# Moving some projection evictions from VectorE to ScalarE in an attention layer

**Trace summary.** How to read it: one execution, slowest core, us unless ns; L and a number is a source line. 1 busy time by engine, 2 the same in 40 slices (tenths; PEclk the granted TensorE clock), 3 DMA queues, 4 the chain that set the end, 5 groups by cost and what they waited for, 6 DMA issues and landing times.

```text
span 3095.2 us, 77627 instructions; the slowest of 8 cores (3086.2 to 3095.2 us)
## 1 busy us (share of the span) xinstructions
PE 2816.1 (91%) x30672; PEld 1758.9 (57%) x30672; DVE 1258.8 (41%) x2378; ACT 2385.1 (77%) x2407; POOL 288.6 (9%) x336
## 2 busy tenths in 40 slices
PE   6789998999999999889999999999999999889994
PEld 1555655656555656556655666655666565555552
DVE  0224535344453534544445443255222443243444
ACT  1378888888878888778877888877888888868882
POOL 3010010000110001210011010111000000020001
PEclk9889999999999999999999999999999999999998
DMA  9574233214252222423244342435432132232222
GB/s 229 135 156 100 80 79 100 60 51 107 65 123 66 86 65 58 125 97 119 100 130 140 112 126 96 141 121 146 116 114 51 64 98 69 74 139 71 71 73 89
DMA packets 119799, 312.70 MB, mean 101 GB/s; under 512 B 42772, under 2 KB 68756, under 8 KB 97944
## 3 DMA queue, kind: packets, MB, share of 16 engines
q1 hardware_dynamic: 69656, 268.93, 24.7%
q0 software_dynamic: 49792, 38.81, 9.6%
HBM read 283.58 MB, written 62.92 MB: 112 GB/s over the span
## 4 chain that ended last, share of the span: by engine, by line
PE 72%; ACT 11%; issue 8%; DVE 4%; DMA 4%; SPq 0%; POOL 0%; ACTq 0%; DVEq 0%; POOLq 0%
PE ps_psB L1107 26%; PE ps_psA L1070 16%; PE ps_psC L1141 9%; ACT sb_PT L1227 7%; PE ps_psC L1150 6%; PE ps_psC L1178 5%; PE ps_psC L697 5%; ACT sb_PT L1225 2%; DMA sb_XC<-xp 1%; DMA sb_WA<-w_ada 1%; DVE sb_PT L1333 1%; DMA sb_WX<-w_in 1%; PE ps_psC L1159 1%; DMA utp<-sb_WA 1%; PE ps_psB L1093 1%
## 5 line engine op out<-in xcount | busy, mean ns | idle before, releaser
L1107 PE MATMUL ps_psB<-sb_VA,sb_PT 128*128 128x129 bf16 x16384 | 1111.5, 221 | 4.3 <-DVE sb_OAg L1357 3.0
L1107 PEld LDWEIGHTS ps_psB<-sb_VA,sb_PT 128*128 128x128 bf16 x16384 | 936.9, 98 | 284.5 <-issue 275.8
L1225 ACT ACTIVATE sb_PT<-ps_psA,sb_cfar 128x1024 bf16<-128x1024 f32 x640 | 714.2, 1116 | 254.5 <-PE ps_psA L1070 252.4
L1070 PE MATMUL ps_psA<-sb_QT,sb_KT 64*128 64x512 bf16 x4096 | 705.9, 383 | 113.4 <-ACT sb_PT L1227 94.8
L1227 ACT ACTIVATE sb_PT<-ps_psA,sb_cfar 128x1024 bf16<-128x1024 f32 x640 | 711.8, 1112 | 0.0
L1225 ACT ACTIVATE sb_PT<-ps_psA,sb_farS 128x1024 bf16<-128x1024 f32 x384 | 428.7, 1116 | 155.3 <-PE ps_psA L1070 155.0
L1070 PEld LDWEIGHTS ps_psA<-sb_QT,sb_KT 64*128 64x128 bf16 x4096 | 201.8, 93 | 550.7 <-issue 488.9
L1227 ACT ACTIVATE sb_PT<-ps_psA,sb_farS 128x1024 bf16<-128x1024 f32 x384 | 426.6, 1111 | 0.0
L1150 PE MATMUL ps_psC<-sb_UR,sb_WX 128*128 128x512 bf16 (+1 forms) x880 | 217.1, 377 | 20.5 <-DMA sb_WX<-w_in 10.1
L1178 PE MATMUL ps_psC<-sb_WX,sb_OTL 128*128 128x512 bf16 x768 | 191.6, 381 | 17.4 <-DMA sb_OTL<-ot 9.2
L1141 PE MATMUL ps_psC<-sb_UR,sb_Wqg 128*128 128x512 bf16 x752 | 194.4, 384 | 9.6 <-DVE sb_QT L1272 8.4
(11 more groups left out here) (126 smaller groups left out, 2048.4 us busy)
## 6 DMA issues: line engine op xcount, KB each, us to landing
sb_UR<-uts SPq DMA_DIRECT2D x89, 1024.0 KB, 4.9
sb_UR<-utp SPq DMA_DIRECT2D x46, 1024.0 KB, 5.0
sb_XBF<-xs POOLq DMA_DIRECT2D x16, 1024.0 KB, 13.0
uts<-sb_UR SPq DMA_DIRECT2D x16, 1024.0 KB, 8.8
sb_ZA<-xp SPq DMA_DIRECT2D x32, 512.0 KB, 5.8
yp<-sb_ZA SPq DMA_DIRECT2D x32, 512.0 KB, 2.7
sb_WA<-w_ada SPq DMA_DIRECT2D x8, 1536.0 KB, 18.0
ot<-sb_OS SPq DMA_DIRECT2D x96, 128.0 KB, 1.7
```

Of the source, the lines that this page charges most:

```text
L1070: ins = pe.matmul(out=psA[:, x * 1024 + m * 512:x * 1024 + (m + 1) * 512], lhsT=KT[m * 64:(m + 1) * 64, pos * 128:(pos + 1) * 128], rhs=QT ...
L1107: ins = pe.matmul(out=psB[:, o:o + 129], lhsT=PT[n % 2][:, c0:c0 + 128], rhs=VA[:, pos * 130:pos * 130 + 129], start=(st.first and x == 0 ...
L1225: act.activation(out=PT[n % 2][:, 0:1024], in_=psA[:, 0:1024], func=AF.Exp, bias=bias).then_inc(S['xa'], 1)
```

**Timings so far.**

- median of 3 runs: 3096.64 us (3093.18 to 3178.15)
- profiled execution: 3097.15 us, span 3095.2 us
- TensorE busy: 2816.1 us, 91%
- ScalarE busy: 2385.1 us, 77%
- VectorE busy: 1258.8 us, 41%
- granted TensorE clock, die 0 and die 1: 0.983, 0.982
- chain that ended last: PE 72%, ACT 11%, issue 8%, DVE 4%, DMA 4%

**Computes.**

```python
proj = u @ w_in
qa, ka, va, ga, qb, kb, vb, gb = jnp.split(proj, SPLIT_OFFSETS, axis=-1)
oa = window_gqa(qa, ka, va, sink, rel_bias) * jax.nn.silu(ga)
ob = diff_attention(qb, kb, vb, lq1, lk1, lq2, lk2, subln_w, rel_bias, lambda_init) * jax.nn.silu(gb)
h = jnp.concatenate([oa, ob], axis=-1) @ w_out
return layer_norm(ALPHA * x + gate[:, None] * h, ln_g, ln_b)
```

**Patch.** A unit of kind K, Q or QA, or of kind V of the first sequence (p == 0), whose last piece lies in a step followed by a local step gets a flag. ScalarE takes such a unit out of PSUM, after its exponentials of the following step, with a copy or with a multiplication by 0.125, and VectorE's `evacuate` skips it.

```diff
+    for u in P.units:
+        k = u.done + 1
+        u.by_act = (k < N and P.steps[k].kind == 'loc' and u.kind in ('K', 'Q', 'QA')) or \
+                   (k < N and P.steps[k].kind == 'loc' and u.kind == 'V' and u.p == 0)
...
                 if n > 0:
                     for u in T.done_at[n - 1]:
+                        if u.by_act:
+                            W.wait_ge('fl', u.idx + 1)
+                            W.wait_ge('fe', u.idx)
+                            W.wait_ge('pv', u.pv)
+                            if u.kind == 'K':
+                                act.copy(out=KT[:, u.pos * 128:u.pos * 128 + 512], in_=psC[:]).then_inc(S['fe'], 1)
+                            elif u.kind == 'V':
+                                act.copy(out=dap(VA, u.pos * 130, [[RING * 130, 128], [130, 4], [1, 128]]),
+                                         in_=dap(psC, 0, [[512, 128], [128, 4], [1, 128]])).then_inc(S['fe'], 1)
+                            elif u.kind == 'Q':
+                                act.mul(out=QT[u.gi % 2][:], in_=psC[:], mul=0.125).then_inc(S['fe'], 1)
+                            else:
+                                act.mul(out=QAT[:, u.i * 512:(u.i + 1) * 512], in_=psC[:], mul=0.125).then_inc(S['fe'], 1)
                         if u.kind in ('G', 'GA'):
...
             def evacuate(u):
                 kd = u.kind
+                if u.by_act:
+                    return
                 W.wait_ge('fl', u.idx + 1)
```

**Forecast.** VectorE, running without a gap in twelve local stretches, was taken to hold up TensorE by late evictions. Saving 0.7 us at about 20 places gave 14 us, less a little given back, 13 us: 3084 us, range 3070 to 3097 us.

**After the run.** Run time stayed within half a per cent, down by 0.44%.

The changed kernel took 3084.91 us, median of 8 runs; the kernel before, 3096.64 us in its first three. Both kernels also had runs in which one die ran at a lower granted clock; the comparison leaves them out, and the five runs of the changed kernel that it keeps took 3079.99 to 3086.04 us. The ratio is 0.9956, 95% interval 0.9938 to 0.9974, so 13.6 us less by 3096.64 us (8 to 19 us). The range of the forecast holds the measured time, and the forecast gain of 13 us lies well within the interval.

What follows compares the result with a forecast made beforehand.

Steps and rivals of the forecast that it cites:

- this mechanism: Local stretch around 631 us: VectorE, still in masks, evicts a query unit late; TensorE's next unit starts 0.95 us late.
- ScalarE has room for it: Local stretch: the 0.6 us eviction fits between exponentials, 631.3 to 631.9 us, delaying the next by 0.1 us at most.
- The strongest way named to the other side: Local stretches: ScalarE's copy delays TensorE's logits 0.5 to 0.6 us at 24 places, masks still hold; about 3108 us.
- the sum behind it: Query and key units, mostly in local stretches: 0.7 us saved at each of about 20 places, 14 us.
- The step before it: Query unit in the stretch around 631 us: ScalarE's eviction ends at 631.9 us, 0.7 us before VectorE's ended.
- the next term: Local stretches: 0.6 us leaves VectorE's full program, so masks and norms behind the eviction come earlier; no gain in time given.
- the next limit: Unnamed limit after the change; with gate units still bound by VectorE it gives back little, 14 us becoming 13 us.
- The count of 24: Twelve local stretches, two units each, a query and a key unit, fall under the rule: some 24 in all.

**Why the total of the prediction was right, and which step of it was off.**

- The main cause of the 13.6 us: TensorE's next unit can start sooner, because the one PSUM bank that all units share is emptied without waiting for VectorE's mask products. With these evictions left on VectorE but put ahead of its masks, the kernel took 0.9975 of the time before (7.7 us less), against 0.9956 for the change (13.6 us less). With them on ScalarE and a stand-in of 0.68 us put in their place on VectorE, 7.5 us stayed of the 10.3 us that could be followed piece by piece (nine local stretches and ten spaces between them, medians of the eight cores). The forecast named this mechanism, and it held: TensorE's waits for the evictions of key, query and local query units fell from 20.9 to 0.8 us on core 7.
- ScalarE has room for it: held. It was read from a single gap of 0.42 us before one exponential. An extra operation of 0.63 us at each of the 23 places in the kernel before changed nothing (1.0011, 0.999 to 1.0031). The exponential behind the eviction was to start 0.1 us late at most; in the stretch shown it starts 0.62 us behind the first of its logits (627.13 less 626.51) where it was 0.44 us (631.79 less 631.35), so 0.18 us late, with no harm seen. The strongest way named to the other side, 3108 us because ScalarE paces the stretch, was wrong for that reason.
- The total: 13 us forecast, 13.6 us measured, 3084 against 3084.91 us. But the sum behind it, 0.7 us at each of about 20 places, gave one price to two kinds of places, and this is the step that failed. With the query units alone on ScalarE the kernel took 0.9969 of the time before, 9.6 us less: 0.74 us for each of the 13. The 10 others, 9 of them key units, brought the remaining 4.0 us, 0.4 us each, less than half of the 0.87 us that a key unit had kept TensorE waiting. The two totals alone are too rough for this price (their intervals are 4 and 6 us to either side); the pieces bear it out with 0.74 us for a query and 0.37 us for a key unit. Six of the 9 key units stand at a stretch's end, and their gain came behind it, between main steps, where TensorE then waits some 0.3 us for each on ScalarE's exponentials. That they were priced too high was made up by 23 places instead of 20, so that the total came out this near is partly luck.
- The step before it was off as well: the query unit's eviction ended 1.03 us after the unit (627.24 less 626.21) instead of 1.63 us (632.67 less 631.04), so 0.60 us sooner and not 0.7 us, since ScalarE started it 0.11 us behind the end of its exponential; TensorE's wait shrank by 0.59 us. A query unit is nevertheless worth 0.74 us; the 0.15 us between fit the next term (2.8 us over the 17 units of the pieces are 0.16 us each), but weren't measured by unit.
- That term is VectorE's lighter program. The forecast said that masks and norms come earlier, and put no number on it. The masks that come earlier brought nothing: TensorE's waits for them are 6.5 us in the first seven stretches and 2.1 us in the stretches 9 to 11, in the kernel before as in the changed one and in the one with the stand-in. The gate units, whose eviction stays with VectorE, did: with the stand-in their waits rose from 6.1 to 7.2 us there and from 3.1 to 4.2 us in the stretches 9 to 11, and 2.8 of the 10.3 us were lost. So about a quarter of the gain is load, and the rest is place; the kernel with another order on VectorE has the place without the lighter load, and puts the split at two thirds to one third.
- The forecast took 1 us off its 14 us for what the gate units and the next limit give back. The gate units gave nothing back (6.0 us of waits before and 6.1 us after in the first seven stretches). The next limit, ScalarE's exponentials in the main steps, gave back 1.4 us there, in seven more waits (29.4 us in 70 before, 30.8 us in 77 after).
- The count of 24 was 23 (11 Q, 9 K, 2 QA, 1 V).
- What stays open: 3 us of the total (13.6 less 10.3) lie outside the pieces that were followed, in stretches that differ by up to 10 us from core to core in one execution, and aren't put down to one thing.

Of the two engines' lengths: VectorE took 0.69 us for such an eviction and ScalarE 0.60 us. The Trainium skill's page "VectorE: DVE Perf Modes", section "The TRN2 errata — SBUF-src ops pay a fixed extra latency per instruction", has 120 plus the columns at 0.96 GHz from PSUM for VectorE and 172 plus the columns at 1.2 GHz for ScalarE; an estimate by that page for 512 columns is 658 and 570 ns, and the trace agrees within 35 ns.

**What to carry to other kernels.**

When filler work shares one PSUM bank, look at how long a finished unit lies there before its eviction starts (here 0.94 us of a 1.9 us step), and at what stands ahead of it in the evicting engine's order; another engine, or merely another order on the same one, takes most of that wait away. Order alone gave some two thirds here, with no work moved. Price such a wait by what follows it: for the query units, all but one inside a run of short steps, 0.59 us less waiting brought 0.74 us; for the key units, most of them at the run's edge with steps paced by another engine behind, 0.87 us brought 0.4 us. Put the cheaper next wait of the same engine into the sum too, since a lighter engine pays at the next thing that others wait for.

**What the runs showed of the hardware.**

In these traces a VectorE tensor_tensor is held up by a GpSimd tensor_tensor, both with two inputs in SBUF. In the twelfth stretch of the kernel before, VectorE's timeline, then GpSimd's, then TensorE's:

```profile
2700.75 1.02 DVE L1333 TENSOR_TENSOR sb_PT<-sb_PT,sb_EW 128x768 bf16<-128x768 bf16 x2
...
2708.30 2.72 DVE L1333 TENSOR_TENSOR sb_PT<-sb_PT,sb_EW 128x768 bf16<-128x768 bf16 x2
...
2716.20 4.99 DVE L1333 TENSOR_TENSOR sb_PT<-sb_PT,sb_EW 128x768 bf16<-128x768 bf16 x2
...
2707.80 2.34 POOL L1024 TENSOR_TENSOR sb_WX<-sb_XBF,sb_OTL 128x1024 bf16<-128x1024 f32 x1 [1.25 <-DMA sb_XBF<-w_out]
...
2715.81 4.97 POOL L1024 TENSOR_TENSOR sb_WX<-sb_XBF,sb_OTL 128x1024 bf16<-128x1024 f32 x2 [1.36 <-DMA sb_XBF<-w_out]
...
2711.88 1.86 PE L1141 MATMUL ps_psC<-sb_UR,sb_Wkv 128*128 128x512 bf16 x4 [3.00 <-DVE sb_VA L1269]
...
2721.94 1.86 PE L697 MATMUL ps_psC<-sb_Wkv,sb_UR 128*128 128x128 bf16 x16 [3.85 <-DVE sb_KT L1267]
```

Two mask products take 1.02 us; while GpSimd folds the output weights they take 2.72 and 4.99 us, and end 0.88 and 0.41 us behind GpSimd's operation. An eviction of VectorE, which reads PSUM, took its usual 0.68 us at 2704.26 us beside a fold of 2703.80 to 2706.55 us. The two stretches in which the folds run last 25.3 and 25.1 us (medians of the cores) where the others last 16.6 to 18.4 us. The windows of the twelfth stretch, before on core 1 and after on core 7 (us, busy time of each engine, granted clock):

```profile
2698.08:2725.10 27.02, 18.68 (x252) 12.88 (x250) 24.33 (x47) 12.01 (x17) 12.41 (x5) 0.80 0.56 195
```

```profile
2685.96:2711.19 25.23, 17.66 (x252) 11.78 (x250) 23.52 (x41) 12.96 (x20) 12.02 (x5) 0.80 0.65 209
```

The mean granted clock was 0.80 in it, where it was 1.00 in the quiet stretch shown further up. In slices of 3 us it was 1.00 up to 2710 us and 0.50, so 1.2 GHz, from 2713 to 2716 us:

```profile
2707.00:2710.00 3.00, 1.89 (x40) 1.56 (x38) 2.79 (x6) 2.70 (x4) 2.20 (x1) 1.00 0.36 37
2710.00:2713.00 3.00, 1.12 (x3) 0.43 (x4) 2.79 (x7) 0.21 (x1) 1.04 (x2) 0.62 1.00 396
2713.00:2716.00 3.00, 3.00 (x29) 1.76 (x28) 2.79 (x6) 1.06 (x2) 1.64 (x2) 0.50 0.86 302
```

It fell while TensorE sat idle for 3.00 us on an eviction behind the held-up masks, and the four matmuls of the next unit took 1.86 us where they take 1.04 us at 1.00.

The Trainium skill's page "SBUF — State Buffer", section "SBUF: two separate sides", says that the port pair shared by VectorE and GpSimd is an exclusive lock for a whole instruction, and that a VectorE instruction with two SBUF inputs contends for it with a GpSimd instruction that reads SBUF; by that rule, the trace agrees (2.34 us of GpSimd beside 2.72 us for 1.02 us of VectorE's work). The two stretches are some 8 us longer each than the others, together more than the whole change brought; the waits behind the masks (3.00 and 3.85 us here) and the lower clock are both in it. No run here moved the folds, so what they cost the kernel isn't measured.
